# Paired input weights, the first gain row read from PSUM, a head block by halves, and another stage order in a two-layer trunk

## The diff under test

The five input projections' weights are laid out in DRAM as one array per column group, in the order xa, cg, hs, bg, ga, and loaded as xa alone, cg with hs, and bg with ga (cg and hs alone for the first group of half 0); a pair is 512 KB in SBUF. The gain of the first norm is spread over the partitions in PSUM as before, and the first four norm blocks now read it there; the copy to SBUF comes after them. The last of these four blocks is scaled, transposed and evicted in two halves of 512 channels, and a projection may start on the first. The transposes of the four head blocks take turns over four PSUM banks instead of two. The head is part of the list of words, and that list has another order, in which each load of x for blocks 4 to 7 waits for the TensorE work that precedes it in the plan, and each weight load of the first part has a place of its own.

In the new list items 8 to 11 are the head blocks 0 to 3, `Fg` spreads the gain, `Fc` copies it, `Su` are the setup steps and `Wr` loads the gate weights WRI.

```diff
--- before.py
+++ after.py
@@ -34,21 +34,25 @@
 NWS = 40
 EARLY = 8
 BEHIND = 12
+E_IN_ORDER = [0, 3, 4, 2, 1]
+TOGETHER = ((0, 1), (1, 2), (3, 2))
+TOGETHER_AT_FIRST = ((0, 1), (1, 1), (2, 1), (3, 2))
 MIXER = range(NTMP, NTMPALL)
 HIGH = range(NTMP + EARLY // 2, NTMPALL)
 ALONE = 8
 
 FIRST_PART = """
-wt4 wt5 xa0 wt6 xa1 cg0 xt0 bg0 xt1 cv0 xb0 Hw0 Hw1 cc0 hs0 wt7 wt8 wt9 Ns0 ri0 cv1 xb1 gt0 xa2 ex0 Hw2 pp0
-ri1 xt2 hs1 Ns1 Hw3 wt10 gt1 sc0 ix0 Nx0 cg1 ex1 Nt0 cv2 ix1 Ns2 wt11 xa3 cc1 Nx1 Ns3 wt12 ga0 wt13 pp1 wt14
-Nx2 wt15 Nt1 wt16 sq0 wt17 xb2 wt18 bg1 wt19 Nx3 wt20 Ne0 wt21 cg2 wt22 Ne1 wt23 Nt2 wt24 sq1 wt25 ri2 Nt3 ga1
-xt3 sn0 hs2 ge0 Ne2 cg3 gt2 sc1 cv3 ge1 Ne3 cc2 xb3 sn1 xa4 xt4 ix2 pp2 Gn0 bg2 ri3 cc3 bg3 sc2 hs3 xa5 wt26
-ex2 ga2 ga3 gt3 ex3 cv4 cg4 yl0 pp3 Hl4 xt5 sq2 Bk0 xb4 sq3 sc3 ix3 ri4 ge2 xa6 cc4 yl1 sn2 ge3 gt4 cv5 sn3
-xt6 Hl5 yl2 xb5 hs4 ex4 yl3 bg4 ix4 pp4 Po4 cg5 Ps4 wt27 sc4 wt28 sq4 ri5 xa7 Pm4 Ph4 Po5 sn4 gt5 ga4 cc5 Hl6
-cv6 Ns4 wt29 ex5 Nx4 Ps5 Pm5 Hl7 hs5 cg6 xt7 Nt4 Po6 ga5 ge4 ix5 xb6 Ph5 Ns5 wt37 hs6 sq5 pp5 Nx5 Ps6 wt30 bg5
-Ne4 ri6 ge5 Po7 cc6 cv7 gt6 Pm6 Ph6 Ns6 wt31 bg6 pp6 ex6 sc5 Nx6 sc6 xb7 Ps7 wt32 Nt5 ri7 gt7 Pm7 Ph7 ex7 ix6
-ga6 Ne5 cg7 yl4 Ns7 wt33 sn5 wt34 cc7 wt35 Nt6 wt39 hs7 wt36 yl5 wt38 ga7 wt40 Nx7 pp7 ge6 bg7 wt41 Nt7 sq6
-sn6 Ne6 Ne7 ge7 yl6 sc7 sq7 ix7 sn7 yl7
+Fg0 Hl8 Ns8 Hl9 Wr0 Nx8 Hl10 Ns9 Hl11 Nx9 Nt8 wt2 wt0 Ns10 Nt9 wt3 Ne8 Nx10 wt4 wt1 Ne9 Ns11 Su0 Nx11 Nt10
+Nt11 Ne10 wt5 Ne11 Su1 Su2 Fc0 Hw0 xa0 xa1 cg0 xt0 xt1 cv0 hs0 wt7 wt8 wt6 xb0 cc0 cv1 Hw1 Ns0 ri0 Hw2 wt9 gt0
+pp0 wt10 xb1 xa2 ex0 ri1 xt2 gt1 Nx0 bg0 sc0 cg1 wt11 Ns1 ex1 Nt0 wt12 cv2 cc1 hs1 wt15 Hw3 xa3 Ns2 ix0 Ne0
+sq0 wt14 xt3 sq1 Ns3 ga0 Nx1 bg1 Nt1 pp1 ix1 xb2 sc1 Nx2 cv3 ge0 ga1 Nt2 Ne1 cg2 Nx3 wt16 wt13 Ne2 cc2 wt17
+sn0 yl0 hs2 ri2 ge1 sn1 Nt3 Ne3 bg2 xb3 gt2 xa4 Gn0 cg3 ri3 ix2 hs3 ex2 xa5 gt3 cc3 bg3 xt4 pp2 sc2 pp3 ex3
+cv4 ga2 sq2 sc3 xb4 xt5 wt19 Hl4 ri4 ix3 wt18 sq3 sn2 ge2 ga3 hs4 xa6 ge3 cg4 cv5 yl1 gt4 yl2 Bk0 wt20 bg4 sn3
+cc4 yl3 ex4 pp4 Po4 cg5 xb5 xa7 sq4 ri5 hs5 Hl5 Ps4 sc4 Pm4 ix4 xt6 Po5 wt30 cc5 Hl6 xt7 Ph4 sn4 cv6 Ns4 gt5
+ga4 Ps5 Nx4 ex5 xb6 sq5 cg6 hs6 cc6 Pm5 Ph5 Po6 pp5 ga5 ix5 Hl7 Ns5 wt21 ge4 cv7 Ps6 xb7 ri6 pp6 wt22 ge5 Nt4
+Nx5 bg5 Pm6 gt6 wt23 Ph6 bg6 ex6 ri7 Ne4 Ns6 ix6 gt7 Po7 sc5 cg7 Ps7 Nt5 ex7 sc6 Ne5 ga6 Nx6 Pm7 Ph7 cc7 sn5
+Ns7 ge6 Nt6 wt24 wt27 wt26 hs7 ix7 ga7 yl4 wt25 Ne6 bg7 Nx7 pp7 Nt7 sc7 yl5 sq6 sn6 yl6 wt31 wt35 wt29 Ne7 sq7
+ge7 wt32 wt28 sn7 yl7
 """
 
 VC_CONVW = 0
@@ -127,6 +131,7 @@
         self.last_pe = []
         self.carx = {}
         self.xnv = {}
+        self.by_halves = None
         self.yv = {}
         self.upv = {}
         self.stored = {}
@@ -134,7 +139,6 @@
         self.stores = [0] * NHST
         self.gain = [None] * 4
         self.gain_xn = [0] * 4
-        self.weights_from = []
         self.build()
         self.place_weights()
 
@@ -161,7 +165,7 @@
         self.banks = {"f": (), "m": (0, 1, 2, 3), "tr": (6, 7), "pair": (4,)}
 
     def banks_for_mixer_alone(self):
-        self.banks = {"f": (), "m": (0, 1, 2, 3, 4, 5), "tr": (6, 7), "pair": ()}
+        self.banks = {"f": (), "m": (0, 1, 2, 3, 4, 5), "tr": (6, 7), "head": (4, 5, 6, 7), "pair": ()}
 
     def bank(self, ring, through):
         k = min(self.banks[ring], key=lambda k: self.bank_taken[k])
@@ -260,13 +264,12 @@
                 assert ready <= at <= self.first_use[u], (i, self.units[u], ready, at, self.first_use[u])
                 slots.setdefault(at, []).append(Step(kind="weights", unit=u, tag=self.units[u][0], after=after))
             else:
-                wanted.append((max(ready, self.weights_from[min(i // 2, 2)]), self.first_use[u], u, after))
+                wanted.append((ready, self.first_use[u], u, after))
         at = -1
         for ready, first, u, after in sorted(wanted):
             at = max(at + 1, ready)
-            if at > self.weights_from[2]:
-                stats = ("pre1", "post1", "sp_sq")
-                at = max([at] + [k + 1 for k in range(at, min(at + BEHIND, first - BEHIND)) if self.steps[k].kind in stats])
+            stats = ("pre1", "post1", "sp_sq")
+            at = max([at] + [k + 1 for k in range(at, min(at + BEHIND, first - BEHIND)) if self.steps[k].kind in stats])
             assert at <= first, (self.units[u], at, first)
             slots.setdefault(at, []).append(Step(kind="weights", unit=u, tag=self.units[u][0], after=after))
         self.loads_at = slots
@@ -281,38 +284,6 @@
     def build(self):
 
         self.banks_for_mixer_alone()
-        head = [self.item("n", 0, 0, b) for b in range(4)]
-        self.add("first_gain", slot=PRE_MIX, pv=self.sig("pe", 2))
-        self.gain[PRE_MIX] = 0
-        for it in head:
-            self.hload(it)
-        self.pre1(head[0])
-        self.pre2(head[0])
-        self.pre1(head[1])
-        self.weights_from.append(len(self.steps))
-        self.add("pause")
-        self.add("pause")
-        self.pre2(head[1])
-        self.pre1(head[2])
-        self.turned(head[0])
-        self.evicted(head[0])
-        self.pre2(head[2])
-        self.weights_from.append(len(self.steps))
-        self.add("pause")
-        self.add("pause")
-        self.pre1(head[3])
-        self.add("setup", part=0)
-        self.turned(head[1])
-        self.evicted(head[1])
-        self.pre2(head[3])
-        self.turned(head[2])
-        self.evicted(head[2])
-        self.turned(head[3])
-        self.evicted(head[3])
-        self.add("setup", part=1)
-        self.add("setup", part=2)
-        self.weights_from.append(len(self.steps))
-        self.add("wri")
         self.first_part(FIRST_PART.split())
         self.banks_for_mixing()
         first = [(hc, 0) for hc in range(EARLY)]
@@ -361,6 +332,10 @@
         self.weights_here = {}
         units = [Step(half=0, j=i % 4, t=i // 4, fresh=i < 4, room=HIGH if i >= 4 else MIXER) for i in range(8)]
         items = [self.item("n", 0, 0, b) for b in range(4, NB)] + [self.item("o", 0, 0, b) for b in range(4)]
+        items += [self.item("n", 0, 0, b) for b in range(4)]
+        for it in items[8:]:
+            it["head"] = True
+        items[11]["split"] = True
         unit = {"xa": self.lru_xa, "xt": self.lru_tap, "cv": self.lru_conv, "xb": self.lru_xcb, "ri": self.lru_ri,
                 "gt": self.lru_gate, "ix": self.lru_ix, "ex": self.lru_exp, "sq": self.lru_sqrt, "sn": self.lru_scan,
                 "ga": self.lru_ga, "ge": self.lru_gelu, "yl": self.lru_y, "cg": self.sc_cg, "cc": self.sc_copy,
@@ -372,12 +347,24 @@
             if what in unit:
                 unit[what](units[i])
             elif what == "Hw":
-                self.hload(items[i], (("xe", 4),))
+                self.hload(items[i], (("pe", self.n["pe"]),))
             elif what == "Gn":
                 self.set_gain(POST_MIX, 0, ("ysc", self.n["ysc"]))
                 self.set_gain(PRE_FFN, 0)
             elif what == "Bk":
                 self.banks_for_mixer_and_outputs()
+            elif what == "Fg":
+                self.spread_at = self.sig("pe", 2)
+                self.add("first_gain", slot=PRE_MIX)
+                self.gain[PRE_MIX] = 0
+                self.take_banks(0, 1)
+                self.bank_through[0] = self.bank_through[1] = (("spread", 1),)
+            elif what == "Fc":
+                self.add("copy_gain", slot=PRE_MIX, pv=self.spread_at)
+            elif what == "Su":
+                self.add("setup", part=i)
+            elif what == "Wr":
+                self.add("wri")
             elif what == "wt":
                 self.weights_here[i] = len(self.steps)
             else:
@@ -460,7 +447,7 @@
     @staticmethod
     def item(what, l, half, b):
         last = what == "d" and l == 1
-        return Step(halves=False, what=what, l=l, half=half, b=b, normed=not last,
+        return Step(halves=False, head=False, split=False, what=what, l=l, half=half, b=b, normed=not last,
                     src="x" if what == "n" or (what == "o" and l == 0) else "h",
                     dst=None if what == "n" else ("out" if last else "h"),
                     post=POST_MIX if what == "o" else POST_FFN, pre=PRE_FFN if what == "o" else PRE_MIX)
@@ -553,8 +540,8 @@
             return
         l = it.l + 1 if it.what == "d" else it.l
         assert self.gain[it.pre] == l, (it, self.gain)
-        it["xv"] = self.sig("xn")
-        self.add("pre2", it=it)
+        it["xv"] = self.sig("xn", 2 if it.split else 1)
+        self.add("pre2_halves" if it.split else "pre2", it=it, spread_at=self.spread_at if it.head else None)
         self.gain_xn[it.pre] = ("xn", it.xv)
         k = it.slot
         stored = self.tmp_through[2 * k] if it.what != "n" else ()
@@ -563,17 +550,30 @@
     def turned(self, it):
         if not it.normed:
             return
+        if it.split:
+            self.turned_by_halves(it)
+            return
         it["ev"] = self.sig("xe")
-        it["bank"], free = self.bank("tr", (("xe", it.ev),))
```

(80 more changed lines are left out.)

## The program it belongs to

```python
def even_mixer(h, w_in, conv_w, conv_b, w_r, b_r, w_i, b_i, lam, sc_conv_w, w_out):
    z = h @ w_in
    xa, ga, bg, cg, hs = jnp.split(
        z, [LRU_WIDTH, 2 * LRU_WIDTH, 2 * LRU_WIDTH + SC_WIDTH, 2 * LRU_WIDTH + 2 * SC_WIDTH], axis=-1)
    xa = causal_dwconv(xa, conv_w) + conv_b
    ya = rg_lru(xa, w_r, b_r, w_i, b_i, lam) * jax.nn.gelu(ga)
    yb = bg * causal_dwconv(cg * hs, sc_conv_w)
    return jnp.concatenate([ya, yb], axis=-1) @ w_out

def swiglu(h, w_gate, w_up, w_down):
    return (jax.nn.silu(h @ w_gate) * (h @ w_up)) @ w_down

h = x                                   # x: (8, 2048, 1024) float32
for layer in range(2):                  # even mixer in layer 0, odd mixer in layer 1
    hn = rms_norm(h, norm_mix_pre[layer])
    ...
    h = h + rms_norm(m, norm_mix_post[layer])
    f = swiglu(rms_norm(h, norm_ffn_pre[layer]), w_gate[layer], w_up[layer], w_down[layer])
    h = h + rms_norm(f, norm_ffn_post[layer])
```

## Where the time went without the edit

| | before |
|---|---|
| median of 3 runs (lowest to highest) | 1335.18 us (1334.73 to 1335.58) |
| profiled execution: its own time | 1334.9 us |
| profiled execution: span of the slowest core (core 4) | 1333.4 us |
| PE busy | 1301.8 us (98%) |
| DVE, ACT, POOL busy | 583.3, 502.8, 228.5 us |
| granted TensorE clock, mean of every core | 0.999 |
| PE busy in 0 to 10 us and 10 to 20 us | 3.75 and 4.75 us |
| DMA share of the span, software queue and hardware queue | 46.6% and 17.5% |

### One profiled run, no edit

One profiled execution on the slowest core, in us unless ns is written; L12 is line 12 of the kernel. 1 busy time (PEld: TensorE's weight loads), 2 busy tenths in 40 slices (PEclk: granted clock), 3 DMA queues, 4 the chain that ended last, 5 costly groups with the idle time before them and its releaser, 6 DMA issues.

```text
span 1333.4 us, 18796 instructions; the slowest of 8 cores (1328.5 to 1333.4 us)
## 1 busy us (share of the span) xinstructions
PE 1301.8 (98%) x6452; PEld 601.4 (45%) x6452; DVE 583.3 (44%) x806; ACT 502.8 (38%) x779; POOL 228.5 (17%) x509
## 2 busy tenths in 40 slices
PE   6899999999999999999999999999999999999997
PEld 2444444444444444444444444444444444444443
DVE  4888535666653355223472345323363222221122
ACT  5888446887542242221252242221153111111111
POOL 3323222000221130011131121011021102000000
PEclk9999999999999999999999999999999999999999
DMA  8999699535876449627487629816387619962032
GB/s 182 170 191 208 155 208 168 89 64 87 206 195 140 127 106 170 104 48 127 97 235 150 152 86 164 145 32 111 79 207 173 164 73 169 173 111 52 17 110 95
DMA packets 53231, 178.13 MB, mean 134 GB/s; under 512 B 6161, under 2 KB 6289, under 8 KB 52882
## 3 DMA queue, kind: packets, MB, share of 16 engines
q0 software_dynamic: 30672, 97.14, 46.6%
q1 hardware_dynamic: 22320, 79.73, 17.5%
q10 hardware_dynamic: 146, 0.05, 0.0%
HBM read 240.47 MB, written 33.55 MB: 206 GB/s over the span
## 4 chain that ended last, share of the span: by engine, by line
PE 89%; DMA 4%; DVE 3%; issue 2%; POOL 1%; ACT 1%; DVEq 0%; POOLq 0%; SPq 0%; ACTq 0%
PE psum L925 42%; PE psum L996 23%; PE psum L934 11%; PE psum L984 8%; DMA wring<-w_outs 2%; PE psum L964 2%; PE psum L1006 2%; DMA WORK<-x 1%; DVE WORKB L1220 1%; DVE psum L1188 1%; POOL wring L1389 1%; DVE WORK L1209 0%; DVE A L1292 0%; PE psum L974 0%; POOL STAT L1369 0%
## 5 line engine op out<-in xcount | busy, mean ns | idle before, releaser
L925 PE MATMUL psum<-XN,wring 128*128 128x512 bf16 x2816 | 632.2, 379 | 3.9 <-DVE WORK L1209 1.9
L925 PEld LDWEIGHTS psum<-XN,wring 128*128 128x128 bf16 x2816 | 273.5, 98 | 329.0 <-issue 6.8
L996 PE MATMUL psum<-wring,A 128*128 128x512 bf16 x1408 | 307.3, 379 | 0.0
L1226 DVE TENSOR_TENSOR A<-A,psum 128x512 bf16<-128x512 bf16 x176 | 120.3, 686 | 300.6 <-PE psum L925 298.8
L1054 ACT ACTIVATE A<-psum 128x512 bf16<-128x512 f32 x176 | 104.8, 597 | 372.7 <-PE psum L925 372.5
L934 PE MATMUL psum<-XN,wring 128*128 128x512 bf16 x896 | 209.2, 382 | 6.2 <-DMA wring<-e_in 4.5
L996 PEld LDWEIGHTS psum<-wring,A 128*128 128x128 bf16 x1408 | 137.0, 98 | 162.2
L1188 DVE TENSOR_TENSOR psum<-psum,GAIN 128x1024 f32<-128x1024 f32 x63 | 77.6, 1232 | 263.9 <-ACT WORKB L1028 263.9
L1028 ACT ACTIVATE WORKB<-psum 128x1024 bf16<-128x1024 f32 x63 | 64.5, 1023 | 323.6 <-PE psum L996 245.4
L1365 POOL TENSOR_SCALAR STAT<-STAT 128x1 f32<-128x1 f32 x143 | 30.9, 216 | 676.5 <-ACT WORKB L1028 510.4
L934 PEld LDWEIGHTS psum<-XN,wring 128*128 128x128 bf16 x896 | 86.3, 98 | 111.6 <-issue 12.5
(11 more groups left out here) (124 smaller groups left out, 611.3 us busy)
## 6 DMA issues: line engine op xcount, KB each, us to landing
wring<-w_gu POOLq DMA_DIRECT2D x88, 512.0 KB, 18.5
hbuf<-WORK SPq DMA_DIRECT2D x48, 512.0 KB, 6.6
WORK<-hbuf SPq DMA_DIRECT2D x48, 512.0 KB, 6.0
wring<-w_dn POOLq DMA_DIRECT2D x44, 512.0 KB, 8.3
WORK<-x SPq DMA_DIRECT2D x32, 512.0 KB, 9.1
wring<-e_in POOLq DMA_DIRECT2D x40, 256.0 KB, 14.5
wring<-w_outs POOLq DMA_DIRECT2D x20, 512.0 KB, 6.5
out<-WORK SPq DMA_DIRECT2D x15, 512.0 KB, 2.9
```

What stands on the lines that cost most here:

```text
L925: ins = e.matmul(ps(s.bank), lhsT=W[:, c, s.up * P:(s.up + 1) * P], rhs=XN[s.half][:, c, toks(s.tile)], start=(c == 0), stop=(c == KC - 1))
L996: ins = e.matmul(ps(it.pair + q), lhsT=A[:, it.b // 4, c, blk(it.b % 4)], rhs=W[:, c % 2, q * NT:(q + 1) * NT], start=(c == 0), stop=(c == ...
L1226: e.tensor_tensor(out=a, in0=a, in1=ps(s.bank), op=ALU.mult).then_inc(sems["up"], 1)
```

## A guess before measuring

The prediction took TensorE, busy for 1301.8 of 1333.4 us, to bound the kernel. Its terms, -0.3 - 4.5 - 1 + 1 = -4.8 us, gave 1330.4 us, range 1324.5 to 1337.0.

## Timing with the edit

The kernel needs nearly the same time, 0.17% more.

The changed kernel took 1337.95 us (median of 16 runs) against 1335.51 us for the kernel before (median of 16). The ratio is 1.0017, 95% interval 1.0010 to 1.0025: slower by a small amount, clear of noise, and above the range of the prediction. (In some runs one die of the chip ran at a lower clock and took longer; every ratio here leaves them out, the medians and run counts include them.) The table is of one profiled execution of each.

What follows compares the result with a forecast made beforehand.

Steps and rivals of the forecast that it cites:

- The head: Before the first projection: the projections, starting at 19.30 us before, would start at most 0.3 us earlier.
- waits for e_in blocks: Mixer of half 0: TensorE's 4.5 us in five pieces, with a DMA hole around 38 to 47 us, would mostly go.
- the bank that the short-convolution product held: Mixer of half 0: TensorE's 1.7 us wait for this PSUM bank would give about 1 us.
- Other waits of the new order: Mixer of half 0: other TensorE waits in the new list would take back about 1 us.
- The strongest counter-case: Tile 1: x loads waiting for projections delay norm blocks, projections and elementwise chain, adding some 8 us: 1338.5 us; slower 0.18.

## Review

### Why the prediction was wrong

The forecast was 1330.4 us, 4.8 us faster; the kernel came out 0.17% slower (about 2.3 us).

**The main cause.** The change holds each x load of norm blocks 4 to 7 until TensorE has done the work ahead of it in the list, and its order lets TensorE reach the gates' product of the second column group before ScalarE has its bf16 input ready, so that TensorE stands idle for 1.7 to 3.8 us shortly after 30 us (the hole, below). Two costs were measured. One is the late x loads of blocks 5 to 7. With the four loads let go at the eviction of the last of the first four blocks, as before the change, and nothing else altered, the kernel took 0.9986 of the time before, 4.1 us less than as changed. The other is TensorE's clock behind the hole: with ten matmuls of unused result put into that hole, and nothing else altered, it took 0.9996, 2.8 us less than as changed. (The two ratios' intervals overlap, so it is not shown which cost is the larger.) With both, it took 0.9971, 3.9 us faster than the kernel before, against 4.8 us forecast. So the rest of the change was worth about what was forecast, and these two costs, 6.1 us together, turned the gain into a loss.

**The head, forecast at most 0.3 us earlier: right.** The projections start at 18.6 to 19.4 us before and at 18.4 to 19.8 us after, over the cores. The halves cut TensorE's wait for the last eviction from 1.26 to 0.18 us, but its wait for the last block's multiply grew from 1.45 us to 1.9 to 2.8 us, as that block's square runs at 13.2 to 14.5 us instead of 11.4 to 12.5 us.

**4.5 us of waits for e_in blocks, forecast to close: right for the core it was read from.** The stretch of idle DMA slices at 38 to 47 us is gone, and so are core 4's 4.5 us. On three of the eight cores there were only 0.6 to 1.5 us to win. The reason given, that GpSimd's issues stood behind statistics, fits: twelve of the thirteen loads are now issued ahead of the second late norm block's statistics.

**1 us from the bank that the short-convolution product held: right.** That wait went from 1.7 to 0.7 us.

**Other waits of the new order, put at 1 us: the step that failed.** The kernel came out 7.1 us slower against the one before than forecast, and 6.1 us of that go with the two edits above. With the other terms as forecast, this one, and the clock that no term held, came to some 8 us and not 1, by an estimate from these times. No reason was given for the 1 us, and part of it could have been read from the list. Before the change TensorE had five projections (40 matmuls) ahead of the first group's gates; after it, four. On ScalarE the second group's copy stood directly behind the first x-dependent square; now the first group's two gates (0.67 us each) stand between. And x did not come earlier: block 4's square starts at 27.5 to 29.0 us before and 29.4 to 30.4 us after. Each shift is 1 to 2 us, and by these rows they add up to a hole of 1.7 to 3.8 us in which TensorE waits for ScalarE, where it waited 0.4 us before. No run puts the old order of this stretch back, so their shares are not shown. On top of it, the x loads of the later blocks, out by 22 us before, now go out as late as 42 us, and ScalarE waits up to 5.1 us for them.

**The strongest counter-case had the right direction, and got too small a chance.** It said that the x loads, waiting for projections, would delay the norm blocks of tile 1, and with them tile 1's projections and the elementwise chain, by 8 us (1338.5 us; its own terms give 1338.4). The late loads cost 4.1 us, by the run with the loads let go early, and mostly by another path: the late squares stood in ScalarE's queue ahead of the third group's copy and gates, for which TensorE waited 2.0 us on core 2, and only 0.4 us of a projection's wait was for tile 1's XN. That 1338.5 us lies so close to the 1337.95 us measured is in part luck, as the hole ahead of the second group's gates and the clock behind it, which it left out, made up the rest. A term that the diff adds outright (a new wait on every one of four loads) belonged in the sum, at a size of its own, and not only in the counter-case.

**The clock was not in the sum at all.** After the hole TensorE was granted 0.62 and 0.70 of full speed in two stretches of 5 us on core 2, and 16 matmuls took 5.86 us instead of 3.6 us. The Trainium skill, "TensorE: Matmul & The Clock Gate", section "HAM oscillation — how this bites in real kernels", describes this: waits of TensorE that are long enough send it back to half rate, so that work behind a wait starts slow. This case's trace agrees on five of the eight cores, and the run with ten added matmuls shows it as a cause: on core 1 the second group's gates came at 33.3 us as in the changed kernel (33.4 us), the clock stayed at 1.00, and the 16 matmuls took 3.62 us instead of 5.30 us. Since the metric is the slowest of eight cores, a single core that falls can set it; here five did at this place.

**What moved the hole and did not fill it.** With the square of block 4 taken out of the copy's way, the wait ahead of the gates fell from 3.80 to 0.19 us, but the block's own transpose then waited 3.48 us, and the kernel took 1.0029 of the time before. With four column blocks of weights moved behind that block's statistics, its square came no more than 1 us earlier, TensorE waited 1.4 to 5.1 us for the moved weights, and the ratio was 1.0047. So another place of this square does not remove the hole, and neither do four blocks of weights fewer ahead of x.

**What stays open.** Why the 512 KB of x for block 4 need 10.3 to 11.3 us from issue to landing, with the DMA engines busy throughout, isn't settled. The Trainium skill, "DMA: Bandwidth & Descriptors", section "Queues, rings and completion order", says that each DMA engine takes turns between its queues by packets. By that rule x shares with the weights whatever their number behind it, which would fit that taking away four blocks changed little; no run here separates it. The pairs by themselves, single blocks in the same order, weren't tried.

**A smaller part, behind the start of the feed-forward.** Two of the eight cores lose 2 to 3 us more after the feed-forward has begun, the slowest of them in waits of 3.1 us for half 1's norm blocks (0.8 us on the slowest core before). No run isolates this part; with the early x loads the longest stretch from the first to the last feed-forward matmul was 1127.7 us, against 1129.4 us as changed and 1126.8 us before; with the ten matmuls added as well it was 1129.1 us, though, so the early loads do not cure it.

### What to carry to other kernels

When a reorder closes a wait, list the next thing each engine waits for, and put every wait that the diff adds into the sum with a size. Loads that an in-order engine will stop for should be released early, even when their bandwidth seems better spent on weights: here that was worth 4.1 us. And price a hole on TensorE by its length plus the slow matmuls behind it; if it can't be closed, spare matmuls into a buffer that is overwritten anyway can win that second part back (2.8 us here).

### What the runs showed of the hardware that was not expected

A hole of 2.5 us was enough for the low clock: on core 1 of the changed kernel the wait was 2.5 us and the stretches from 30 to 40 us show granted clocks of 0.90 and 0.76. A hole of nearly the same length (2.6 us) brought it on core 3 and not on core 6. Nor is a longer hole sure to bring it. With the square of block 4 moved, cores 5 and 7 both waited 3.64 us for that block's transpose; their stretches behind it are, core 5 first:

```profile
35.00:40.00 5.00, 1.82 (x11) 1.28 (x12) 3.05 (x4) 2.75 (x6) 3.27 (x7) 0.69 0.77 173
40.00:45.00 5.00, 5.00 (x16) 1.81 (x14) 4.36 (x9) 4.86 (x7) 3.28 (x6) 0.62 1.00 130
...
35.00:40.00 5.00, 2.64 (x19) 1.49 (x20) 3.86 (x6) 3.09 (x6) 3.97 (x8) 1.00 0.94 220
40.00:45.00 5.00, 5.00 (x29) 2.41 (x28) 4.69 (x8) 4.97 (x8) 2.50 (x6) 1.00 1.08 198
```

Core 7 kept the full clock, as did cores 0 and 4 with holes of 3.6 us, and core 5 fell to 0.69 and 0.62. So the length of a hole alone does not tell whether a core falls to the lower clock, and cores that run the same program differ. In the profiled executions the spans of the cores spread over 4.9 us before the change and 6.7 us after it.
